# A recurrent branch in plain float32 instead of split fp32r, with 13 ring buffers from the start

**Trace summary.** One profiled execution on the slowest core, in us unless ns is written; L12 is line 12 of the kernel. 1 busy time (PEld: TensorE's weight loads), 2 busy tenths in 40 slices (PEclk: granted clock), 3 DMA queues, 4 the chain that ended last, 5 costly groups with the idle time before them and its releaser, 6 DMA issues.

```text
span 1210.3 us, 11505 instructions; the slowest of 8 cores (1179.6 to 1210.3 us)
## 1 busy us (share of the span) xinstructions
PE 976.1 (81%) x4712; PEld 457.0 (38%) x4712; DVE 517.3 (43%) x899; ACT 212.0 (18%) x285; POOL 124.5 (10%) x144
## 2 busy tenths in 40 slices
PE   3799999979999999968867997745799778666655
PEld 1435445545555655422313542432343332111111
DVE  1332275777979764401001100279999872000001
ACT  1231232343445445200001100110000000000000
POOL 0000000000000000000000001042243223323310
PEclk8888888889999999989899999877555557999999
DMA  9998896869989999899999999989999999999996
GB/s 270 319 324 279 255 305 206 281 224 321 302 276 307 313 324 313 257 344 340 335 340 346 331 342 344 333 253 335 341 333 339 337 339 340 335 335 341 338 331 235
DMA packets 54996, 377.05 MB, mean 312 GB/s; under 512 B 6408, under 2 KB 7048, under 8 KB 10144
## 3 DMA queue, kind: packets, MB, share of 16 engines
q1 hardware_dynamic: 34176, 237.37, 59.7%
q0 software_dynamic: 18432, 134.23, 32.7%
q10 hardware_dynamic: 2336, 4.72, 1.4%
HBM read 374.72 MB, written 0.52 MB: 310 GB/s over the span
## 4 chain that ended last, share of the span: by engine, by line
DMA 38%; PE 34%; DVE 15%; issue 8%; ACT 2%; SPq 1%; ACTq 1%; POOL 0%; DVEq 0%; POOLq 0%
DMA ring<-d_peer_v,expert_rows 16%; PE psum L417 8%; DMA ring<-d_peer_u,expert_rows 6%; DMA ring<-d_mix 5%; PE psum L430 4%; PE psum L459 4%; PE psum L461 3%; PE psum L460 3%; DMA ring<-d_xo 3%; DMA ring<-d_k 3%; DMA ring<-d_q 2%; DMA ring<-d_cg 2%; PE psum L645 2%; DVE work L1399 2%; PE psum L434 2%
## 5 line engine op out<-in xcount | busy, mean ns | idle before, releaser
L766 PE MATMUL psum<-ring,act_spread 128*64 128x512 f32 x512 | 124.2, 610 | 65.3 <-DMA ring<-d_peer_v,expert_rows 65.3
L749 PE MATMUL psum<-x_rows,pick_row 128*128 128x512 f32 x256 | 142.8, 689 | 24.3 <-DVE work L1399 24.1
L1399 DVE SCALAR_TENSOR_TENSOR work<-ring,psum 128x1024 f32<-128x1024 f32 x128 | 148.2, 1217 | 16.1 <-DMA ring<-d_peer_u,expert_rows 14.6
L417 PE MATMUL psum<-ring,work 128*64 128x512 f32 x384 | 95.2, 632 | 35.6 <-DMA ring<-d_mix 14.8
L1238 DVE SCALAR_TENSOR_TENSOR residual<-residual,psum 128x1024 f32<-128x1024 f32 x3 | 3.7, 1220 | 246.3 <-PE psum L766 194.7
L459 PE MATMUL psum<-x_hi,w_hi 128*128 128x512 f32 x256 | 104.3, 407 | 1.5 <-DVE w_lo L1003 1.5
L430 PE MATMUL psum<-ring,x_window 128*32 128x512 f32 x512 | 81.0, 709 | 27.3 <-DMA ring<-d_cg 26.3
L417 PE MATMUL psum<-ring,x_window 128*64 128x512 f32 x384 | 94.0, 642 | 10.6 <-DVE work L1170 8.4
L460 PE MATMUL psum<-x_lo,w_hi 128*128 128x512 f32 x256 | 102.5, 400 | 0.0
L461 PE MATMUL psum<-x_hi,w_lo 128*128 128x512 f32 x256 | 102.5, 400 | 0.0
L749 PEld LDWEIGHTS psum<-x_rows,pick_row 128*128 128x128 f32 x256 | 63.0, 303 | 103.0 <-DVE work L1399 101.4
(11 more groups left out here) (225 smaller groups left out, 1048.8 us busy)
## 6 DMA issues: line engine op xcount, KB each, us to landing
ring<-d_cg SPq DMA_DIRECT2D x16, 1024.0 KB, 15.8
ring<-d_xr SPq DMA_DIRECT2D x16, 1024.0 KB, 10.1
ring<-d_ca SPq DMA_DIRECT2D x16, 1024.0 KB, 19.0
ring<-d_gr SPq DMA_DIRECT2D x16, 1024.0 KB, 11.0
ring<-d_grnn SPq DMA_DIRECT2D x16, 1024.0 KB, 12.8
ring<-d_gconf SPq DMA_DIRECT2D x16, 1024.0 KB, 12.3
ring<-d_rnn SPq DMA_DIRECT2D x16, 1024.0 KB, 12.9
ring<-d_cfo SPq DMA_DIRECT2D x16, 1024.0 KB, 10.8
```

Source lines behind the costliest of these rows:

```text
L417: ins = pe.matmul(psum[k * OWN:(k + 1) * OWN, 2 * p + b, :], lhs_k, tile(t)[:, k * w + b * BANK:k * w + (b + 1) * BANK], start=first, stop ...
L749: ins = pe.matmul(psum[:, 2 + 2 * (i % 3) + b, :], pick[:, t * QUAD:(t + PARTS) * QUAD], x_rows[:, k * HALF + b * BANK:k * HALF + (b + 1) ...
L766: ins = pe.matmul(psum[k * OWN:(k + 1) * OWN, b, :], spread[:, n * OWN:(n + 1) * OWN], ring[g % SLOTS_ALL][:, k * HALF + b * BANK:k * HALF ...
L1399: dve.scalar_tensor_tensor(junk[k][:, :], ring[t % SLOTS_ALL][:, k * HALF:(k + 1) * HALF], 1.0, pair(1 + i % 3), ALU.mult, ALU.mult, accum ...
```

**Starting point.**

- median of 3 runs: 1221.85 us (1216.74 to 1256.35)
- the profiled execution: 1212.09 us
- its slowest core, span: 1210.3 us
- spans of the 8 cores: 1179.6 to 1210.3 us
- busy share of the span, TensorE matmuls: 81%
- VectorE: 43%
- ScalarE: 18%
- GpSimd: 10%
- moved by DMA: 377.05 MB, mean 312 GB/s

**Reference program.**

```python
proj = x @ w_in + b_in                       # x 512 x 2048, w_in 2048 x 12288
xr, gr, ca, cg, g_rnn, g_conf = jnp.split(proj, IN_SPLITS, axis=-1)
xr = _causal_dwconv(xr, rnn_conv_w, rnn_conv_b)
r = sigmoid(einsum('bshi,hij->bshj', xb, w_a) + b_a)   # 16 blocks of 128 x 128
i = sigmoid(einsum('bshi,hij->bshj', xb, w_x) + b_x)
log_a = (-8 * r) * softplus(-lam)
h = scan(a = exp(log_a), u = sqrt(-expm1(2 * log_a)) * (i * xr))
y_rnn = (h * gelu(gr)) @ w_rnn_out
c = causal_dwconv(ca * sigmoid(cg))          # 31 taps
y_conf = silu(layer_norm(c)) @ w_conf_out + b_conf_out
mix = (sigmoid(g_rnn) * y_rnn + sigmoid(g_conf) * y_conf) @ w_mix_out
# then: layer norm, cross attention, layer norm, 128 experts per token
# (gathered rows of peer_u and peer_v), layer norm
```

**Change tried.**

- xr and the gates are made with one plain float32 matmul for each product; the split parts, the instructions that make them and their buffers go.
- x (all 512 steps) is loaded into a buffer of its own in four parts, the first projection waits for each part as it comes to it, and the separate 96-row copy of x goes; the window products read x instead.
- The ring has 13 buffers from the start.
- No window tiles run ahead of the first chunk. They are spread over chunks 0 to 5, six a chunk in most; the taps move to chunks 3 to 10 and the gelu of gr to chunk 8.
- The products of grnn go to the banks of pair 2, those of gr and gconf to pair 3.

```diff
-RING, MORE = 7, 6
-SLOTS_ALL = RING + MORE
+RING = SLOTS_ALL = 13
...
-TAP_SLOTS = dict(zip(range(2, 11), (10, 7, 8, 4, 7, 7, 7, 7, 5)))
+TAP_SLOTS = dict(zip(range(3, 11), (6, 9, 9, 7, 9, 6, 8, 8)))
...
-    slots = [window0[6:], gr[:3] + window1[:8], window1[8:], gr[3:9], gr[9:],
-             grnn[:6], grnn[6:11], grnn[11:], gconf[:6], gconf[6:11], gconf[11:], early[:6], early[6:11],
-             early[11:] + cfo[:5], cfo[5:11], cfo[11:]]
-    return window0[:6], slots, late
+    slots = [window0[:4], window0[4:10], window0[10:], gr[:3] + window1[:4], window1[4:10], window1[10:],
+             gr[3:10], gr[10:], grnn[:8], grnn[8:], gconf[:8], gconf[8:],
+             early[:7], early[7:] + cfo[:2], cfo[2:9], cfo[9:]]
+    return slots, late
...
-                def xr(c, s):
-
-                    pe.wait_ge(x_lo_made, 2 * s + 2)
+                def xr(c):
+
+                    in_ring(pe, ("xr", c))
                     if c:
                         pe.wait_ge(V.sem, V.at(f"xp{c - 1}"))
-                    pe.wait_ge(w_lo_made, 2 * c + s + 1)
-                    for k in range(HK):
-                        kk = s * HK + k
-                        wh, wl = w_hi[s][:, k * P:(k + 1) * P], w_lo[s][:, k * P:(k + 1) * P]
-                        xh, xl = x_hi[:, kk * SEQ:(kk + 1) * SEQ], x_lo[:, kk * SEQ:(kk + 1) * SEQ]
-                        pe.matmul(xr_bank, wh, xh, start=kk == 0, stop=False)
-                        pe.matmul(xr_bank, wh, xl, start=False, stop=False)
-                        ins = pe.matmul(xr_bank, wl, xh, start=False, stop=kk == KC - 1)
-                    ins.then_inc(xr_half, 1)
+                    for k in range(KC):
+                        if c == 0 and k % 4 == 0:
+                            pe.wait_ge(x_in[k // 4], 16)
+                        ins = pe.matmul(xr_bank, tile(("xr", c))[:, k * P:(k + 1) * P], x[:, k * SEQ:(k + 1) * SEQ],
+                                        start=k == 0, stop=k == KC - 1)
+                    ins.then_inc(xr_made, 1)
...
                     for j in range(2):
-                        wh, wl = gw_hi[:, j * P:(j + 1) * P], gw_lo[:, j * P:(j + 1) * P]
-                        pe.matmul(psum[:, 2 + j, :], wh, xc_hi[:, :], start=True, stop=False)
-                        pe.matmul(psum[:, 2 + j, :], wh, xc_lo[:, :], start=False, stop=False)
-                        ins = pe.matmul(psum[:, 2 + j, :], wl, xc_hi[:, :], start=False, stop=True)
+                        ins = pe.matmul(psum[:, 2 + j, :], gw[:, start + j * P:start + (j + 1) * P], xc[:, :],
+                                        start=True, stop=True)
...
+                        elif n == "grnn":
+                            pe.wait_ge(A.sem, A.at("cwin1_1"))
+                            square_tile(2, xown(k), t, k == 0, k == KC - 1)
                         else:
 
-                            if n != "gr":
-                                taken = "gr_bias" if n == "grnn" else "grnn"
-                                pe.wait_ge(V.sem, V.at(taken))
+                            if n == "gconf":
+                                pe.wait_ge(V.sem, V.at("gr_bias"))
                             square_tile(3, xown(k), t, k == 0, k == KC - 1)
...
-                def w_los(c, s):
-                    dve.wait_ge(w_hi_made, 2 * c + s + 1)
-                    dve.tensor_tensor(w_lo[s][:, :], tile(("xr", c))[:, s * HALF:(s + 1) * HALF],
-                                      w_hi[s][:, :].bitcast(F32), ALU.subtract).then_inc(w_lo_made, 1)
```

More of the change, by code:

```diff
@@ L114, in mixer_order @@
     early, late = rnn[:KC - 4], rnn[KC - 4:]
-    slots = [window0[6:], gr[:3] + window1[:8], window1[8:], gr[3:9], gr[9:],
-             grnn[:6], grnn[6:11], grnn[11:], gconf[:6], gconf[6:11], gconf[11:], early[:6], early[6:11],
-             early[11:] + cfo[:5], cfo[5:11], cfo[11:]]
-    return window0[:6], slots, late
-FIRST, SLOTS, REST = mixer_order()
+    slots = [window0[:4], window0[4:10], window0[10:], gr[:3] + window1[:4], window1[4:10], window1[10:],
+             gr[3:10], gr[10:], grnn[:8], grnn[8:], gconf[:8], gconf[8:],
+             early[:7], early[7:] + cfo[:2], cfo[2:9], cfo[9:]]
+    return slots, late
+SLOTS, REST = mixer_order()
 HEAD_ORDER = (0, 2, 1, 3)
@@ L126 @@
 LATER += [(n, k) for n in ("v", "xo", "pq") for k in range(HK if n == "pq" else KC)]
-MORE_FROM = REST[0]
 def load_order():
[L134 to L137, removed]
+    order = [("xr", 0)]
     for c, tiles in enumerate(SLOTS):
@@ L186, in program @@
         gw = sb("lru_gates", [P, GATES], ctx=actx)
-        gw_hi, gw_lo = (sb(f"lru_gates_{n}", [P, 2 * P], F32R, actx) for n in ("hi", "lo"))
-        xc_hi, xc_lo = (sb(f"lru_conv_{n}", [P, SEQ], F32R, actx) for n in ("hi", "lo"))
         mask = sb("mask", [P, SEQ], ctx=actx)
@@ L191, in program @@
         cstat = sb("conf_stats", [P, 4 * OWN], ctx=actx)
[L192 to L196, removed]
+        x = sb("x_window", [P, KC * SEQ], ctx=actx)
         actx.close()
@@ L208, in program @@
         mem = sb("mem", [P, 2 * D], ctx=bctx)
-        ring += [sb(f"ring{RING + i}", [P, D], ctx=bctx) for i in range(MORE)]
         bctx.close()
@@ L272, in program @@
         gw_in = sem("gates_in")
[L273 to L276, removed]
+        x_in = [sem(f"x_window_in{q}") for q in range(4)]
+        xr_made = sem("lru_input_made")
         row_in = {n: sem(f"in_{n}") for n in ("b_cg0", "b_cg1", "b_ca0", "b_ca1") + ROWS[2:]}
@@ L286, in program @@
         for t in order_a + order_b:
-            if t == MORE_FROM:
-                turn = list(range(RING, SLOTS_ALL)) + turn
             i = turn.pop(0)
@@ L304, in xown @@
         def xown(k):
-            return x96[:, (k + 1) * WIN - OWN:(k + 1) * WIN]
+            return x[:, (k + 1) * SEQ - OWN:(k + 1) * SEQ]
         def load_row(eng, name, dst):
@@ L329, in load @@
                     old = before[t]
[L331 to L338, removed]
+                    if old and old[0] == "xr":
+                        sp.wait_ge(xr_made, old[1] + 1)
+                    elif old:
                         sp.wait_ge(tile_used.sem, tile_used.at(old))
@@ L341, in load, with load_x @@
                     sp.dma_start(tile(t)[:, 0:n], dram[t[0]][t[1]]).then_inc(loaded[place[t]], 16)
-                sp.dma_start(x96[:, :], dram["x96"]).then_inc(x96_in, 16)
+                def load_x(q):
+                    sp.dma_start(x[:, q * D:(q + 1) * D], dram["xw"][q]).then_inc(x_in[q], 16)
+                load_x(0)
                 for t in order_a:
                     load(t)
-                    if t == ("cg0", 1):
-                        load_row(sp, "b_cg0", xres)
-                        load_row(sp, "b_ca0", gfm)
                     if t == ("xr", 0):
+                        for q in range(1, 4):
+                            load_x(q)
                         sp.dma_start(vec[:, :], dram["vecs"]).then_inc(vec_in, 16)
                         sp.dma_start(mask[:, :], dram["mask"].to_broadcast([P, SEQ])).then_inc(mask_in, 16)
+                        sp.dma_start(gw[:, :], dram["gates_w"][0]).then_inc(gw_in, 16)
+                    if t == ("xr", 1):
                         sp.dma_start(consts[:, :], dram["consts"]).then_inc(const_in, 16)
-                        sp.dma_start(gw[:, :], dram["gates_w"][0]).then_inc(gw_in, 16)
                     if t == ("rnn", KC - 1):
-                        sp.wait_ge(xr_half, 2 * KC)
+                        sp.wait_ge(xr_made, KC)
                         sp.dma_start(mem[:, :].rearrange("p (m n) -> p m n", m=2),
@@ L428, in window_tile @@
                             for g in range(OWN // HALO):
-                                to, own = b * OWN + g * HALO, x96[:, k * WIN + (1 + g) * HALO:k * WIN + (2 + g) * HALO]
+                                to = b * OWN + g * HALO
+                                own = x[:, (k + 1) * SEQ - OWN + g * HALO:(k + 1) * SEQ - OWN + (g + 1) * HALO]
                                 pe.matmul(win_own[t[0][:2]][to:to + HALO, :], own,
@@ L434, in window_tile @@
                             ins = pe.matmul(win_halo[t[0][:2]][b * HALO:(b + 1) * HALO, :],
-                                            x96[:, k * WIN:k * WIN + HALO],
+                                            x[:, (k + 1) * SEQ - WIN:(k + 1) * SEQ - OWN],
                                             tile(t)[:, r * HALF + b * M:r * HALF + (b + 1) * M],
@@ L464, in lru_gates @@
                 def lru_gates(c):
-                    pe.wait_ge(V.sem, V.at(f"gw_lo{c}"))
-                    pe.wait_ge(V.sem, V.at(f"xc_lo{c}"))
+                    pe.wait_ge(gw_in, 16 * (c // GATE_PAIR + 1))
+                    pe.wait_ge(V.sem, V.at(f"conv{c}_3"))
                     if c:
                         pe.wait_ge(A.sem, A.at(f"thi{c - 1}"))
+                    start = c % GATE_PAIR * 2 * P
                     for j in range(2):
-                        wh, wl = gw_hi[:, j * P:(j + 1) * P], gw_lo[:, j * P:(j + 1) * P]
```

(108 more changed lines are left out.)

**Estimate beforehand.** The prediction took TensorE to bound the mixer, until about 500 us. It summed +53 us for a later start of mix, -53 for the ring's lead and -2 for the window copy to about no change: 1218 us, range 1188 to 1250.

**After the run.** Run time went up by 2.2%.

The kernel after takes 1247.76 us (median of 4 runs, 1246.10 to 1271.68) against 1221.83 us before on the same chip: ratio 1.0222, 95% interval 1.0179 to 1.0265, so it is slower, by about 2%. Ratios with an interval compare only runs in which neither half of the chip, cores 0 to 3 or cores 4 to 7, fell over 1% behind the other at a lower clock. The profiled execution took 1246.84 us; its slowest core spans 1245.0 us, 34.7 us more than before. TensorE was busy 1031.7 us (976.1 before), VectorE 453.9 (517.3), ScalarE 161.4 (212.0), and DMA moved 376.21 MB (377.05).

What follows compares the result with a forecast made beforehand.

Steps and rivals of the forecast that it cites:

- The price of a product: In the mixer's projection and gates, each product costs TensorE 0.2 us more: +52 us for 256 and +7 us for 32.
- The earlier start: At the mixer's start, no 47 us wait for the split x, which gives back some 15 us.
- The mixer's end: The mixer ends at 545 us instead of about 500 us, with 8 us more until mix tiles are consumed.
- The later start of mix: After the mixer, mix tiles are consumed later, counted as +53 us in the sum.
- The ring's lead: At the mixer's end, 13 buffers put loads 13 tiles past it, from about 4 short: 17 tiles, -53 us.
- -2 behind it: In the sum, the window copy of x no longer loaded saves 2 us.
- The way to the other side: Splits' waits hid more and TensorE keeps its clock: mixer ends near 515 us, kernel 1185 us; over 2% faster 0.2.

**Why the prediction was right and wrong.**

The prediction said no change within a few us, 1218 us. Measured were 1247.76 us against 1221.83 us, 2.2% slower, inside the range given (1188 to 1250 us) but not the forecast.

**The main cause.** TensorE binds the mixer, the first stage of the kernel (after the change it idles 22.6 of the first 527 us, nearly all in the first 50), and the change makes each of its 288 products over 512 steps dearer. A plain float32 product of 512 columns takes 0.875 us at a granted clock of 0.99 (14.00 us for 16), the three fp32r products took 0.68 us. The last product of the first projection ends 32.6 us later (527.2 against 494.6 us), and everything behind it takes nearly as long as before (717.8 against 715.7 us). With the columns of the projection cut so that a chunk takes 10.80 us, the price of the old trios, and nothing else changed, the kernel took 1176.2 us beside 1211.3 us on the same chip: 35 us less, and 1.8% less than before. With a fourth fp32r product put into the kernel before, it took 62 us more. The Trainium skill, "FP8 and Floating Point Precision", section "TensorE Precision Notes", says that true FP32 makes four passes through the array, high and low parts each with each. An estimate from that page: one instruction does four products where the split did three, 4/3 in price. The traces come near it, with 0.875/0.68 = 1.29.

**The price of a product: right.** Forecast were 0.89 us for one and +59 us in all. After the change the projection's products are busy 241.5 us for 256, 0.94 us each at the clock of 0.92, and TensorE is busy 527.6 us up to the end of the mixer's products where it was busy 470.2 us, 57.4 us more.

**The earlier start: right in kind.** TensorE idled 42 us up to 495 us before and 22.6 us up to 527 us after, 19 us given back where some 15 were forecast.

**The mixer's end: near, by luck.** Forecast were 545 us and mix consumed from 553 us; the mixer's products ended at 550.2 us and the first of mix came at 554.9 us. But the forecast added 44 us to a mixer that ends at 500 us. The old one ended at 513.9 us, and the change moved that by 36.3 us: a start too early and a step too large nearly cancelled.

**The later start of mix: mis-sized.** The sum took +53 us, from 500 us before, where the old mixer was still running, to 553 us after, where mix is consumed. In the kernel before mix was first consumed at 522.1 us. Like against like it is 554.9 - 522.1 = +33 us.

**The ring's lead: this step failed.** The prediction said that with 13 buffers throughout the kernel would be 13 tiles past the mixer's last when the mixer ends, 17 tiles more than before, worth -53 us. The lead was nothing. When the first product with mix came, 149.8 MB had been moved before and 149.3 MB after, and the first load of mix was issued at 499.6 us before and at 532.6 us after, 33 us later. The prediction counted buffers and not what each load waits for. Loads go out in ring order, and tile n waits for the buffer of tile n - 13. The last projection tile is loaded in the middle of the chunk before its own and used after the whole of it, and 13 places behind it stands the first of the last four tiles of rnn, the weights of the recurrent branch's output projection. So nothing from there on was issued before 527.2 us, as nothing was before 494.6 us in the old kernel. Behind those four tiles, in the same queue and ahead of mix, the load of mem (2 MB for the cross attention) waits by the code for the last projection product too, so by the code no number of buffers would have loaded mix ahead of it.

The sum with what was measured is +33 for the later start of mix, nothing for the lead, and +2 in place of -2 behind it: the span grew by 34.7 us. The forecast of no change was +53 against -53, where the first was +33 and the second nothing.

**What the 13 buffers did instead.** Before, the split freed a projection tile's buffer ahead of its matmuls; the 63.5 us of queue waits on it became 399.4 us of waits on the projection's matmuls. With 7 buffers and all else of the change the kernel took 1371 us beside 1227.5 us of the kernel before on the same chip: TensorE idled 110 us up to 640 us, nearly all in waits for tiles. With the projection tiles loaded in the order in which they are used, the kernel took 1191.5 us beside 1211.3 us, and its ratio to before was 0.991 (interval 0.985 to 0.998), the same within 2%. There the four tiles of rnn went out 23 us ahead of mem: four tiles of lead, where 17 were forecast, and the most that the wait before mem allows: the load of mem then stood 15.3 us before the last projection product.

**The way to the other side** was said to be a mixer that ends near 515 us, if the splits had hidden more waits and TensorE kept its clock, for a kernel of 1185 us. On a chip that granted TensorE 0.99 up to the last projection product, the mixer of the unchanged kernel after did end at 512.2 us on the slowest core, and the kernel took 1211.3 us, its ratio to before 1.011 (interval 0.998 to 1.024). The early end was there and the 1185 us were not: the tiles of mix were again issued only behind the last projection product, from 495.7 us on.

**What to carry to other kernels.**

Ask of a ring not how many buffers it has but which tile each load waits for: an in-order queue looks ahead only as far as the oldest buffer still in use, and one tile that is loaded early and used late takes the lead of all behind it. A staging copy that looks like pure cost may be what frees that buffer; when it goes, the waits behind it come back. And an instruction that replaces three on the binding engine is worth only its own price on that engine: relief for engines that were not binding (here 63 us of VectorE and 51 us of ScalarE) shows only where the binding engine had waited for them, here in 19 us of earlier start. When a forecast says how much later something comes, read the time of the very same event in the kernel before: here the end of the old mixer was set against the first use of mix in the new one, and some 20 us of the forecast were a gap that both kernels have.

**What the runs showed of the hardware.**

For a product of 128x128 by 128x512 on TensorE, one plain float32 matmul took 0.875 us at a granted clock of 0.99, three fp32r matmuls took 0.68 us and four took 0.91 us, from start to start.

The same kernel, with no change to it, took 1247.8 us on one chip and 1211.3 us on another. The granted clock of TensorE up to the last projection product was 0.92 on the slowest core of the first and 0.99 on that of the other, and the projection of a chunk took 14 to 16.6 us there and 14.00 us here, but for the first chunk (15.6 us). A difference of 2% between two kernels was one of 1% on another chip. The times at which mem is issued fit this: one of them is bound by TensorE, and the other moved less with the clock, at a DMA share of 0.9. That this is the whole reason was not shown. Which of the two levels, 1.2 or 2.4 GHz, a core had at a moment and why was not looked into; the figures are means of stretches.
